# Input projection of a hybrid decoder layer: splitting the next group's h during the old group's last slice, and norms three slots apart

### What does this kernel compute?

```python
hn = rms_norm(h, mix_norm[i])          # x is 2048 x 1024
z = hn @ w_in[i]                       # 1024 x 3584
zq, zf, zi, zg, dq, dk, dv = jnp.split(z, SPLITS, axis=-1)
```

### What was edited?

Tiles 0, 1 and 2 of the new group's h are split at slots 25, 26 and 27 of the old group, each as soon as the slot before it is through; tile 3 is split at slot 0 of the new group, and waits for the old group's last slot. ScalarE and VectorE both follow this order. The next group's tiles of x are normed at slots 7, 10, 13 and 16 of a group, where it was 7, 11, 15 and 19, and turned at 10, 13, 16 and 19, where it was 10, 14, 18 and 22.

```diff
@@ -133,7 +133,7 @@
         S1 = m // 2 - 1
         split_at[m] = -1 if S1 < 0 else number[S1 // NSL, S1 % NSL, m % 2]
 
-    norm_at = {g * GT + t: (g - 1) * NGRP + 7 + 4 * t for g in range(1, NG) for t in range(GT)}
+    norm_at = {g * GT + t: (g - 1) * NGRP + 7 + 3 * t for g in range(1, NG) for t in range(GT)}
     turn_at = {n: at_ + 3 for n, at_ in norm_at.items()}
 
 
@@ -368,8 +368,8 @@
 
                 def split_h(g, t):
                     act.wait_ge(xT_ok, (g * GT + t + 1) * 2)
-                    if g and t == 0:
-                        act.wait_ge(mm_ok, g * NGRP)
+                    if g:
+                        act.wait_ge(mm_ok, g * NGRP - GT + t + 1)
                     act.activation(hhi[:, :, t * P:(t + 1) * P], xT[:, :, t * P:(t + 1) * P], ACT.Copy).then_inc(hi_ok, 1)
 
                 def split_w(m):
@@ -439,9 +439,13 @@
                 for n in range(final):
                     if n < total:
                         g, s, j = slots[n]
-                        if n % NGRP == 0:
+                        if n == 0:
                             for t in range(GT):
-                                split_h(g, t)
+                                split_h(0, t)
+                        if n % NGRP > NGRP - GT and g + 1 < NG:
+                            split_h(g + 1, n % NGRP - (NGRP - GT) - 1)
+                        if n % NGRP == 0 and g:
+                            split_h(g, GT - 1)
                         if j < 2:
                             m = 2 * (g * NSL + s + 1) + j
                             if m < 2 * NG * NSL:
```

### Where does the old version spend its time?

How to read it: one execution, slowest core, us unless ns; L and a number is a source line. 1 busy time by engine, 2 the same in 40 slices (tenths; PEclk the granted TensorE clock), 3 DMA queues, 4 the chain that set the end, 5 groups by cost and what they waited for, 6 DMA issues and landing times. The chain is left out here.

```text
span 2824.4 us, 40896 instructions
## 1 busy us (share of the span) xinstructions
PE 2527.5 (89%) x12996; PEld 2117.1 (75%) x12996; DVE 1974.3 (70%) x2756; ACT 1656.0 (59%) x2755; POOL 690.6 (24%) x639
## 2 busy tenths in 40 slices
PE   7999999996883787878879987999999999997998
PEld 5878788775772575757768876888888888886886
DVE  3455546545665889898933547999999999996543
ACT  4637556463222676767732224888888888885442
POOL 0133322335112445454600101000000000002332
PEclk9999999998996898999989987999999999999999
DMA  5656667466774010000053434455555666214442
GB/s 176 212 186 217 233 214 242 154 208 242 272 258 127 23 38 20 27 8 12 9 207 142 149 141 143 149 189 197 186 200 183 235 235 241 114 45 148 135 143 90
DMA packets 187690, 434.42 MB, mean 154 GB/s; under 512 B 14880, under 2 KB 59040, under 8 KB 185504
## 3 DMA queue, kind: packets, MB, share of 16 engines
q1 hardware_dynamic: 155552, 299.44, 31.0%
q0 software_dynamic: 32000, 133.26, 12.8%
HBM read 311.48 MB, written 121.18 MB: 153 GB/s over the span
## 5 line engine op out<-in xcount | busy, mean ns | idle before, releaser
L2171 DVE TENSOR_TENSOR moe_wl<-moe_w,keep_wh 128x1024 fp32r<-128x1024 f32 x564 | 655.6, 1216 | 47.9 <-ACT keep_wh L2097 47.5
L2097 ACT ACTIVATE keep_wh<-moe_w 128x1024 fp32r (+1 forms) x564 | 565.1, 1053 | 62.3 <-PE moe_psU L2253 35.6
L1090 POOL TENSOR_SCALAR att_pr<-att_pr,att_coef 128x512 f32<-128x512 f32 (+3 forms) x160 | 232.1, 1465 | 237.6 <-DVE att_coef L1280 149.1
L606 PE MATMUL in_psM<-in_whi,in_hhi 128*128 128x512 f32 x640 | 256.4, 401 | 24.4 <-ACT in_hhi L373 14.1
L606 PE MATMUL in_psM<-in_wlo,in_hhi 128*128 128x512 f32 x640 | 253.7, 396 | 0.0
L606 PE MATMUL in_psM<-in_whi,in_hlo 128*128 128x512 f32 x640 | 253.3, 396 | 0.0
L1142 ACT ACTIVATE att_pr<-att_psS,att_nm 128x512 f32<-128x512 f32 (+3 forms) x320 | 196.5, 621 | 92.0 <-DVE att_nm L1257 89.9
L485 DVE TENSOR_TENSOR in_wlo<-in_wraw,in_whi 128x2048 fp32r<-128x2048 f32 (+1 forms) x64 | 136.1, 2126 | 138.1 <-ACT in_whi L381 138.1
L1385 PE MATMUL att_psS<-att_khi,att_qs 128*128 128x512 f32 (+3 forms) x320 | 146.0, 457 | 72.9 <-ACT att_pr L1142 69.8
L1257 DVE TENSOR_REDUCE att_nm<-att_psS 128x2 f32<-128x1024 f32 (+3 forms) x160 | 169.9, 1062 | 38.0 <-PE att_psS L1388 22.0
L2068 POOL DMA_INDIRECT moe_x<-xn_rows,keep_xidx x47 | 50.2, 1069 | 484.9 <-PE moe_psT L2245 473.9
(11 more groups left out here) (327 smaller groups left out, 6265.1 us busy)
## 6 DMA issues: line engine op xcount, KB each, us to landing
in_wraw<-w_in SPq DMA_DIRECT2D x48, 1024.0 KB, 6.6
moe_w<-w_gate SPq DMA_DIRECT2D x16, 2048.0 KB, 10.5
moe_w<-w_up SPq DMA_DIRECT2D x16, 2048.0 KB, 15.3
moe_w<-w_down SPq DMA_DIRECT2D x16, 2048.0 KB, 21.1
decayed<-in_o POOLq DMA_DIRECT2D x16, 1796.0 KB, 8.7
rec_qk<-decayed SPq DMA_DIRECT2D x16, 1796.0 KB, 8.3
y_rows<-moe_y POOLq DMA_DIRECT2D x47, 512.0 KB, 4.3
tok<-in_st POOLq DMA_DIRECT2D x80, 256.0 KB, 3.9
```

Source lines behind the costliest of these rows:

```text
L606: last = pe.matmul(out_, l, r, start=(k == 0 and i == 0), stop=(k == KD - 1 and i == 2))
L1090: pool.tensor_scalar(pr1[:, i % 3, cut], pr1[:, i % 3, cut], coef[:, i % 2, 1, j:j + 1], None, ALU.mult).then_inc(scaled, 1)
L2097: act.activation(wh[:, ring(t, n)], raw(n, slot), ACT.Copy).then_inc(wh_ok, 1)
L2171: dve.tensor_tensor(wl[:, ring(t, n)], raw(n, slot), wh[:, ring(t, n)].bitcast(F32), ALU.subtract).then_inc(wl_ok, 1)
```

### How fast was the old version?

| | us |
|---|---|
| median of 3 runs | 2821.44 (2820.83 to 2823.2) |
| the profiled execution | 2826.2 |
| its span in the trace | 2824.4 |
| TensorE (matmul) busy | 2527.5 (89%) |
| VectorE busy | 1974.3 (70%) |
| ScalarE busy | 1656.0 (59%) |
| GpSimd busy | 690.6 (24%) |

### What happened to the run time?

Change in run time: -0.41%.

| | before | after |
|---|---|---|
| median, us (8 runs each) | 2822.32 (2817.89 to 2824.86) | 2809.28 (2804.28 to 2815.91) |
| ratio | | 0.9959, 95% interval 0.995 to 0.9968 |
| span of the profiled execution, us | 2824.4 | 2803.8 |

The kernel is faster by 0.41%, 11.6 us by the ratio and 13.0 us by the medians. The forecast was 2802.4 us, a gain of 19 us, with a range of 2799 to 2811; the time lies in the range, near its upper end. About two thirds of the forecast gain came.

The account below looks back on a forecast made before the run. TensorE was taken to set the pace in the input projection. Boundary waits of 12.2 us plus 7.9 us of half clock gave 20.1 us; less about 1 us for small waits, 2821.4 - 19 = 2802.4 us, range 2799 to 2811.

Parts of the forecast that it names:

- small waits: Projection: about 1 us kept back from the 20.1 us gain for small waits showing up in place of the removed ones.
- The boundary waits: Projection's three group boundaries: TensorE waits for tile 0's split of h, 4.45, 4.09 and 3.64 us, together 12.2 us, removed.
- the half clock behind them: After each boundary restart, mean clock 0.66, 0.66 and 0.65 over 7.20, 7.60 and 8.30 us; 7.9 us of work lost.
- all four splits lying under matmuls: At the group boundaries, the four 1 us splits of h on ScalarE then lie under TensorE's matmuls.
- The norms: Projection groups: norms move to spacing 3; ScalarE and VectorE have over 65 us free per group for them.
- The strongest way to slower: Nine moved norms delay ScalarE's weight splits, TensorE waits up to 4.6 us each: 41 us, 2843 us; chance of slower 0.03.

### Why was the prediction right in direction and too large?

**Main cause.** The early splits took about 20 us out of the projection, and the norm moved from slot 11 to slot 10 put 7 to 9 us back. Read at one event of the last group that lies behind both, the whole change brought 12.1 and 13.4 us in its two traces (forecast for this stage: 20.1 us, less 1 us for small waits); the early splits with the old norms brought 20.4 us, and the norms without the early splits cost 8.7 us. The kernel's median fell by 13.0 us (2822.32 to 2809.28), its ratio is 0.9959.

**The boundary waits: right.** The prediction summed three waits of TensorE for ScalarE's first split of h, 12.2 us, and 7.9 us for the half clock behind them, 20.1 us. With the early splits alone TensorE was busy 20.00 of 20 us at clock 1.00 at every boundary, that event came 20.4 us earlier, and the kernel took 2804.47 us against 2824.23, ratio 0.9932. Without the clock's share the sum would have been 12.2 us, and these traces rule that out.

**What at the boundary mattered: tile 0 alone.** With only tile 0's split moved forward, and tiles 1 to 3 left behind the old group's last slot, the event came 20.0 us earlier and the kernel took 2802.06 us. The prediction counted on all four splits lying under matmuls; those of tiles 1 to 3 could do so already at the boundary.

**The norms: the step that failed.** The prediction argued that ScalarE has over 65 us free in each group, so that moving norms costs nothing, and kept 1 us for small waits. The free time is not where the norm was put. The weights of the slice `zg`, which begins at slot 12, are split at slots 10 and 11, the two slots of a short slice; between the two splits ScalarE already empties slot 10 and, in groups 1 and 2, runs phase 5 of the recurrence's preparation. From the end of slot 10 on nothing there can come later without TensorE waiting longer: it waited 0.65 us for the second half already before the change. Ahead of slot 10's end ScalarE had a pause of 3.4 us in group 1. The norm put there has two table loads of 1.28 us and about 2.9 us of work, 5.5 us in all, 2.1 us more than the pause. The wait became 2.7 us, and the clock behind it cost 1.7 us more, twice: 7.5 us by the trace after, 7.0 to 8.7 us by the event, where the prediction kept 1 us. In group 0 the norm at slot 10 cost nothing: phase 5 does not run there. With the second norm put back at slot 11 and the others at 14 and 17 the waits were 0.65 us again. The norms did not have to move at all: in their old places the early splits found every tile ready, and no wait stood at a boundary.

**The strongest way to slower: the right mechanism, too large.** It had the moved norms delay the weight splits and TensorE wait for the low halves, 4.6 us at each of nine norms. That happened at two of the nine, with 2.7 us of wait each.

**The rest of the profiled pair's gain.** The two profiled executions differ by 20.6 us, close to the forecast, but for the wrong reason. Only 12.1 us of it lie before the event named above. Another 4.6 us come from the last group behind it, up to the start of the projection's last matmul (685.94 us before and 669.22 us after), and 3.9 us from all later stages (2138.5 against 2134.6 us). Over the seven traces, whatever the kernel, the first of these stretches took 91.8 to 97.6 us and the second 2131.6 to 2142.1 us. The two traces of the whole change alone differ by 2.7 and 3.0 us there, so at least that much is difference between runs. In the last group about 2 us of such a difference go with one VectorE subtraction, which took 3.84 and 3.92 us in two of the traces and 1.55 us in the other five: in the two, GpSimd's subtractions from the same tile began just behind it, in the five just ahead of it. The rest, and what makes the later stages vary, is open.

### What carries over to other kernels?

Busy time summed over a stage says whether an engine can do more, not where. Before putting work of some us at a place in an engine's order, read what that engine does until the next thing that the bottleneck waits for; a wait of half a microsecond that is already there marks what has no slack, and the pause that the engine has ahead of it is all that the new work may use (here 3.4 us for 5.5 us of work). On ScalarE count the table loads that the new neighbour causes, and for TensorE add to a wait the half clock behind it. And when one event behind the change can be found in both traces, compare there: the spans of two single executions said 20.6 us where that event said 12.1.

### What did the runs show of the hardware?

The clock's price does not stop at long waits. Four waits of 1.73 to 1.77 us in the last group, in four of the traces, left the granted clock at 1.00, as behind the wait of 1.73 us in the last group before the change (projection matmuls):

```profile
637.50:645.00 7.50, 7.49 (x33) 6.17 (x34) 1.00 1.01 410
```

All six waits of 2.7 us, in which TensorE did nothing, were followed by matmuls at half clock (1.2 GHz for 2.4), with a mean granted clock of 0.61 to 0.82 over the next 8 us. After the change the projection's matmuls lost 1.7 us of work to it each time, and 1.5 us each time in the second trace of the same kernel. The same wait is not always priced the same: with the norms alone the first of the two lost 1.4 us and the second 3.1 us, more than the 2.4 to 2.9 us behind the boundary waits of 3.6 to 4.5 us before the change; and the boundary wait of 3.64 us that lost 2.9 us before lost 1.7 us with the norms alone. So 2 us more of waiting cost 3.5 to 5.2 us, and removing 12.2 us of waiting gave 20.
